# A transformer layer with grouped experts: list ranks at bit-reversed rows, other couples of experts, and two gate multiplies ahead of a weight split

**Trace summary.** One profiled execution on the slowest core, in us unless ns is written; L12 is line 12 of the kernel. 1 busy time (PEld: TensorE's weight loads), 2 busy tenths in 40 slices (PEclk: granted clock), 3 DMA queues, 4 the chain that ended last, 5 costly groups with the idle time before them and its releaser, 6 DMA issues.

```text
span 1080.0 us, 12936 instructions
## 1 busy us (share of the span) xinstructions
PE 986.8 (91%) x5014; PEld 675.4 (63%) x5014; DVE 545.4 (50%) x850; ACT 353.4 (33%) x525; POOL 130.8 (12%) x131
## 2 busy tenths in 40 slices
PE   4799899999999999984999999999999999899853
PEld 2478788888889688873664646556554554545321
DVE  2589643424663356655853735464462543724126
ACT  5521025322222444323723425242252422522012
POOL 1000000001110002103021113022011020110002
PEclk9899999999999999985999999999999999999877
DMA  9928611111203263458989999999999999999765
GB/s 368 297 102 320 227 41 39 40 39 40 89 30 137 94 277 112 104 157 235 358 342 383 419 429 427 426 428 427 426 427 424 426 410 416 418 400 414 302 280 223
DMA packets 52319, 295.82 MB, mean 274 GB/s; under 512 B 10889, under 2 KB 23194, under 8 KB 35874
## 3 DMA queue, kind: packets, MB, share of 16 engines
q1 hardware_dynamic: 43682, 274.00, 64.6%
q0 software_dynamic: 7424, 16.80, 4.2%
q10 hardware_dynamic: 1152, 4.19, 1.0%
HBM read 278.03 MB, written 25.33 MB: 281 GB/s over the span
## 4 chain that ended last, share of the span: by engine, by line
PE 68%; DMA 18%; DVE 8%; ACT 3%; issue 1%; DVEq 1%; POOL 1%; ACTq 0%; SPq 0%; POOLq 0%
DMA place_dt_float<-in_exp_w_dram 14%; PE bank L1145 7%; PE bank L1126 6%; PE bank L1121 4%; PE bank L824 4%; PE bank L819 4%; PE bank L821 4%; PE bank L820 4%; PE bank L1151 4%; PE bank L1115 4%; PE bank L825 3%; PE bank L826 3%; PE bank L1118 3%; DVE place_dt_float32r L1976 3%; PE bank L993 2%; PE bank L999 2%
## 5 line engine op out<-in xcount | busy, mean ns | idle before, releaser
L1976 DVE TENSOR_TENSOR place_dt_float32r<-place_dt_float,place_dt_float32r 128x4096 fp32r<-128x4096 f32 x32 | 141.4, 4418 | 47.4 <-ACT place_dt_float32r L1422 47.4
L1422 ACT CAST place_dt_float32r<-place_dt_float 128x4096 fp32r<-128x4096 f32 x32 | 115.7, 3615 | 143.4 <-DMA place_dt_float<-in_exp_w_dram 121.4
L1145 PE MATMUL bank<-place_dt_float,arena 128*128 128x512 f32 x256 | 113.7, 597 | 0.8 <-issue 0.8
L1126 PE MATMUL bank<-place_dt_float,tail_dt_float 128*64 128x512 f32 x512 | 113.4, 595 | 0.0
L720 POOL DMA_INDIRECT y_dram<-arena,slot_i x24 | 57.4, 2392 | 428.5 <-DVE arena L1987 428.5
L824 PE MATMUL bank<-low_r 128*128 128x256 f32 (+1 forms) x320 | 93.7, 293 | 0.0
L826 PE MATMUL bank<-low_r 128*128 128x256 f32 (+1 forms) x320 | 90.8, 284 | 0.0
L825 PE MATMUL bank<-low_r 128*128 128x256 f32 (+1 forms) x320 | 90.7, 284 | 0.0
L819 PE MATMUL bank<-low_r 128*128 128x512 f32 x192 | 78.0, 406 | 5.2 <-DVE arena L1583 3.9
L1145 PEld LDWEIGHTS bank<-place_dt_float,arena 128*128 128x128 f32 x256 | 47.3, 190 | 56.0 <-issue 54.6
L637 POOL TENSOR_TENSOR stats<-stats,half 128x1 f32<-128x1 f32 (+1 forms) x34 | 26.2, 774 | 462.3 <-DVE stats L1474 435.5
(11 more groups left out here) (271 smaller groups left out, 1536.0 us busy)
## 6 DMA issues: line engine op xcount, KB each, us to landing
place_dt_float<-in_exp_w_dram SPq DMA_DIRECT2D x96, 2048.0 KB, 26.6
arena<-in_w_ada_dram SPq DMA_DIRECT2D x24, 1024.0 KB, 9.3
low<-in_w_in_dram SPq DMA_DIRECT2D x11, 1024.0 KB, 5.6
arena<-y_dram SPq DMA_DIRECT2D x8, 1024.0 KB, 7.3
arena<-in_x_dram SPq DMA_DIRECT2D x2, 2048.0 KB, 12.2
wout_dt_float<-in_w_out_dram SPq DMA_DIRECT2D x2, 2048.0 KB, 7.9
arena<-in_x_dram SPq DMA_DIRECT2D x8, 512.0 KB, 3.5
x_dram<-arena SPq DMA_DIRECT2D x8, 512.0 KB, 2.8
```

The costliest lines, as they stand in the source:

```text
L1126: mm = pe.matmul(out_[rows_, :], x[:, k, rows_], w[:, k, :], start=(k == 0), stop=(k == KD - 1))
L1145: mm = pe.matmul(bank[5 + j][:], hT_sb[:, k, :], ws[0][:, k, cols], start=(k == 0), stop=(k == KF - 1))
L1422: act.copy(part_hi[0 if kind == "w1" else 1], alias[F32][n % SLOTS]).then_inc(S["w_hi"], 1)
L1976: TT(alias[F32R][n], alias[F32][n], part_hi[j].bitcast(F32), ALU.subtract).then_inc(S["w_lo"], 1)
```

**Starting point.**

- time, median of 3 runs: 1082.54 us (1082.36 to 1085.32)
- time of the profiled execution: 1081.81 us
- its span: 1080.0 us
- busy: TensorE, VectorE, ScalarE, GpSimd: 986.8, 545.4, 353.4, 130.8 us
- chain that ended last: TensorE 68%, DMA 18%, VectorE 8%
- the 96 loads of expert weights, issue to landing: 26.6 us median
- the 24 gathers, the 24 scatters, issue to landing: 15.6, 11.2 us median
- three passes (two of one expert, one couple), by the chain of waits: 61.9 us from 684.2 to 746.1; 66.3 us from 810.3 to 876.7
- waits of TensorE between 95 and 480 us: 3.9 us at L819 for VectorE L1583; 2.0, 1.4 and 0.7 us at three other places
- residual's load (L593): issued at 1001.17 us

**Task.**

```python
def reference(x, c, w_ada, ..., w_in, w_out, ..., router_w, router_b, exp_w1, exp_w3, exp_w2, g_final):
    mod = silu(c) @ w_ada + b_ada                      # six vectors: sh1, sc1, gt1, sh2, sc2, gt2
    h = rmsnorm(x, g_norm1) * (1.0 + sc1) + sh1
    x = x + gt1 * hybrid_mixer(h, w_in, w_out, ...)    # p = h @ w_in; gMLP, GLA and short conv; @ w_out
    h = rmsnorm(x, g_norm2) * (1.0 + sc2) + sh2
    x = x + gt2 * moe(h, ...)
    return rmsnorm(x, g_final)

def short_conv_mixer(gate_b, gate_c, xin, conv_w, conv_b):
    z = gate_c * xin
    ...
    return gate_b * y

def moe(h, router_w, router_b, w1, w3, w2):            # 32 experts in 4 groups, 2 of a group for each token
    probs = softmax(h @ router_w + router_b)
    ...
    # for each of the 32 experts, over the tokens that chose it:
    #   y = (silu(xb @ w1[e]) * (xb @ w3[e])) @ w2[e]      w1, w3: 1024 x 512, w2: 512 x 1024
    # out = the two results of each token, weighted
```

**Change tried.**

`col_row` is no longer 0, 1, 2, ... but the bit-reversed sequence 0, 64, 32, 96, ..., made by VectorE at the start in place of GpSimd's `iota`: row j of a list holds the rank that is j with its seven bits reversed. The lists of couples take every second row of the full list (the ranks under 64). The couples are no longer the ranks (16 + q, 24 + q): for q under 4 they are (16 + q, 20 + q), with the heavier expert in rows 0 to 63, and from q = 4 on (24 + q, 20 + q), with the heavier one in rows 64 to 127. `split_lo(3)` stands behind `gate_b(9)` instead of ahead of `gate_b(8)`.

```diff
+    Q = COUPLES // 2
+    couples = [(WIDE + q if q < Q else WIDE + COUPLES + q, WIDE + Q + q) for q in range(COUPLES)]
...
-        passes += singles[done:upto] + [(WIDE + q, WIDE + COUPLES + q)]
+        passes += singles[done:upto] + [couples[q]]
...
+    column = [p[0] if len(p) == 1 else WIDE + couples.index(p) for p in passes]
...
-            gp.iota(col_row, pattern=[[1, P]], base=0, channel_multiplier=0, allow_small_or_imprecise_dtypes=True)
...
             def gather(i):
-                c_ = passes[i][0]
+                c_ = column[i]
...
             def scatter(i):
-                c_ = passes[i][0]
+                c_ = column[i]
...
-            pe.matmul(bank[7][0:HALF, WIDE:PASSES], list_f[:, 0:HALF], ranked[:, WIDE:WIDE + COUPLES], start=True, stop=True)
-            pe.matmul(bank[7][HALF:P, WIDE:PASSES], list_f[:, 0:HALF], ranked[:, WIDE + COUPLES:E], start=True,
+            first_half = list_f.rearrange("p (n two) -> p two n", two=2)[:, 0, :]
+            outer = ranked[:, WIDE:E].rearrange("p (a b) -> p a b", b=Q)[:, 0::3, :]
+            pe.matmul(bank[7][0:HALF, WIDE:PASSES], first_half, outer, start=True, stop=True)
+            pe.matmul(bank[7][HALF:P, WIDE:PASSES], first_half, ranked[:, WIDE + Q:WIDE + Q + COUPLES], start=True,
                       stop=True).then_inc(S["slots_mm"], 1)
...
+            dve.memset(col_row[:, 0:1], 0.0)
+            dve.drain()
+            for n in (1 << b for b in range(7)):
+                TS(col_row[:, n:2 * n], col_row[:, 0:n], float(P // (2 * n)), None, ALU.add)
+                dve.drain()
...
             ada_sums(7, 9)
-            split_lo(3)
             gate_b(8)
             ada_sums(9, 10)
             gate_b(9)
+            split_lo(3)
             ada_sums(10, 11)
```

**Forecast.** TensorE was taken to bound the projection stage, TensorE and nearly matched DMA engines the expert stage, with the weight stream ending last; 1082.5 - 4.5 (gate) - 11 (lists) = 1067 us, range 1059 to 1075.

**Effect.** Change in run time: -1.6%.

The changed kernel takes 1065.8 us (median of 6 runs, 1063.75 to 1068.47) against 1082.69 us (median of 6): a ratio of 0.9839, 95% interval 0.9822 to 0.9855. The time lies inside the range of the prediction. The span of the profiled execution is 1062.9 us.

What follows compares the result with a forecast made beforehand.

Steps and rivals of the forecast that it cites:

- The gate: Projection stage: the multiply put ahead of the split ends TensorE's 3.92 us wait for a bank; 4.5 of 5.6 us counted.
- Where the engines fall idle: Late expert stage: engine share 0.82 before the last weights land, slices at 400 to 418 GB/s, read as unequal engine loads.
- Which rows share an engine: Expert stage, indirect transfers: if neighbouring rows go to one DMA engine, the same engines always carry the most; no separate size.
- The sizes: Expert stage: evenly loaded engines save 15 us, landing at 1010 instead of 1020 and 5 us from slow slices; 11 counted.
- TensorE's own pace: Expert stage: 61.9 us for three passes soon binds, so only 11 of the 15 us were counted.
- The couples: Expert stage: the swapped couples even the two halves of the rows; no size of their own.
- The rival of the prediction: Expert stage: rows dealt one by one pile early ranks onto every second engine; about 1090 us, chance of slower 0.04.

**Why the prediction was right.**

**The main cause.** The change took 17.4 us off 1082.7 us, and about three quarters of that came from sharing out the gathered and scattered rows among the 16 DMA engines. By the packets in the traces, a DMA engine moves a fixed set of rows of each gather and scatter. Lists filled from row 0 gave the fullest engine 188 filled rows over the 24 passes, against a mean of 128; bit reversal and the new couples make it 154. A row is a gather and a scatter of 159 ns each, so 34 rows fewer are an estimated 10.8 us less on the engine that finishes its part of the weights last. The stream of expert weights, from the first load behind the first gathers to the last landing, shrank from 513.6 to 501.7 us, 11.9 us. With the new order of rows and the new couples alone the kernel took 1070.13 us (13.2 us less than before, interval 9.6 to 16.8), with the two multiplies ahead of the split (the gate) alone 1077.68 us (4.8 us less, 2.6 to 6.8). All gains are worked out from the ratios to the kernel before.

**The gate: right.** The prediction was that the multiply, done ahead of the weight split, frees TensorE's bank in time, and that 4.5 of the 5.6 us on the spot last. The wait of 3.92 us was gone, the place where VectorE waits for TensorE's sums came 5.3 us earlier, and alone the gate gave 4.8 us. In the profiled execution of the whole change only 3.6 us of it were left at the first weight load behind the first gathers: two groups of eight matmuls of the output product took 3.30 and 3.49 us instead of 1.93, in stretches where the granted clock was down to 0.59 and 0.66. With the gate alone the same two groups took 3.26 and 3.50 us, and that load came only 1.5 us earlier than before. The traces vary by some 3 us there, but over all of them the gate's gain is plain: the load was issued at 501.9 to 505.1 us in the eight kernels with the gate, at 506.6 and 508.5 us in the two without.

**Where the engines fall idle: right.** The prediction read unequal DMA engines from a share of 0.82 in the 20 us ahead of the last landing and from 400 to 418 GB/s in the late slices. After the change the share there is 1.00 and the rate 426 to 428, and the last weights land at 1004.7 instead of 1020.2 us; with the gate alone the late slices still fall to 405 to 420. Where a list is shuffled only within groups of eight rows and the couples are the old ones, nothing is gained over the gate (1078.68 us).

**Which rows share an engine: wrong in detail.** The prediction said "neighbouring rows". Eight neighbouring rows to an engine would leave the fullest engine at 192 rows with the new couples and ranks in order, and so no gain; that kernel took 1071.71 us, 5.3 us less than with the gate alone. Even eights inside uneven halves (1072.50 us) and even halves with uneven eights (1072.98 us) were both 7 to 8 us slower than the change. The packets in the trace show an engine with two groups of four rows, 32 apart in one half of the 128. By that the fullest engine has 188 rows before, 176 to 182 in the kernels of 1072 us, 159 with bit reversal and the old couples (1067.49 us), and 154 after. The outcome did not depend on this detail: the gain was worked out from the share and the rate of the engines, not from a grouping, and bit reversal evens out either one (the fullest eight neighbouring rows would go from 192 filled to 141). The match is not complete: the count of the fullest engine does not order the kernels of 1072 us among themselves.

**The sizes.** The lists were counted at 11 of a possible 15 us, with TensorE's own pace taking the rest. They gave 12 to 13. TensorE's pace is close behind, as the prediction said, but took a little less than expected. In the changed kernel three passes late in the stage take 62.8 and 64.2 us (809.76 to 872.54 to 936.73), against 61.9 in a stretch that TensorE sets, and the last landing still sets the end, 14.5 us ahead of the closing loads. With the rows and couples alone TensorE does set it: no weight load stands in the chain of waits between 916 us and the closing loads. With 154 rows on the fullest engine against a mean of 128, an estimate from the 159 ns packets leaves 26 x 2 x 0.159 = 8 us of DMA imbalance.

**The couples.** The prediction gave the swapped couples no term of their own. With ranks in order they gave 5.3 us (1077.68 to 1071.71 us), with bit reversal 3.0 by the ratios, though the two times (1067.49 and 1065.80) differ by only 1.7 and the intervals of the ratios overlap. The count of rows explains 1.9 and 1.6 of that; the rest is not settled.

**The other side.** The rival of the prediction, rows dealt round the engines one by one so that bit reversal piles them up, would have made the stream slower than before, for about 1090 us in all; 426 to 428 GB/s in the late slices, and the earlier landing, rule it out.

**What to carry to other kernels.**

When a stream of equal transfers is bound by DMA bandwidth, look at the share of the engines in the last stretch ahead of the landing that ends the chain: in this kernel a share of 0.82 there, after 1.0 earlier in the stage, meant engines with unequal work, and a smaller transfer that uses only some rows is the first suspect. Spread the filled rows of a partly filled gather or scatter over all row groups; here this had no cost that could be measured, and it shortened the stream of weights that used the same engines. To find the grouping, vary the order of rows in a few ways and compare the times with the fullest group each theory counts; and where the trace has packets, link them by their start and end times first, since that can spare runs.

**What the runs showed of the hardware.**

- An indirect transfer of 128 rows is split over the 16 DMA engines by a fixed map (two groups of four rows, 32 apart in a half of 64), whether the rows are filled or not: of the parts of an engine seen in the kernel before, 26% had four filled rows and then four empty ones, where this map gives 27% and eight neighbouring rows 1%. An empty row is a packet of 4 bytes that takes 9 ns, a filled row of 4 KB 159 ns. The Trainium skill has this map on the page DMA: Bandwidth & Descriptors, section The descriptor swizzle, for one 1 MiB transfer; the patterns agree with it.
- While a gather and the weight stream share an engine, 4 KB rows and 16 KB weight packets mostly alternate one by one (159 and 611 ns): in the chains of packets about four of five rows are followed by a weight packet. The Trainium skill, page DMA: Bandwidth & Descriptors, section Queues, rings and completion order, states that an engine takes turns between its queues by packets, which typically hold 9 to 17 descriptors. The trace agrees with turns by packets; if each row is one descriptor, a packet in this trace is shorter than that.
- The granted clock of TensorE was 0.59 over the window from 411 to 415 us of the changed kernel, near the lower level of 1.2 of 2.4 GHz, and eight matmuls took 3.30 us instead of 1.93. TensorE ran small matmuls without a wait just before, and behind the same matmuls in the kernel before, the clock stayed at 1.00; what made the difference is not shown. All nine other kernels measured here have at least one group of eight matmuls of over 3.0 us between 411 and 447 us, also the one without the gate, so the dip does not come from the gate. A gain made early can be partly lost so: here 3.6 of 5.3 us were left at the first weight load behind the first gathers.
